# The first adaLN round and the first w_in blocks loaded in two halves, with four z tiles accumulating in two parts

### What does this kernel compute?

```python
c_act = jax.nn.silu(c)
mod = c_act @ w_ada[l] + b_ada[l]                      # (1024) @ (1024, 6144)
sh1, sc1, gt1, sh2, sc2, gt2 = jnp.split(mod, N_MOD, axis=-1)
h = modulate(rms_norm(x, g_mix[l]), sh1, sc1)          # rms_norm(x) * (1 + sc1) + sh1
z = h @ w_in[l]                                        # (512, 1024) @ (1024, 2048)
y_conv = conv_module(z[..., :1024], ...)               # a * sigmoid(g), 31 causal taps, layer norm, silu
y_sgu = chunked_sgu(z[..., 1024:], ...)
x = x + gt1 * (concatenate([y_conv, y_sgu]) @ w_out[l])
h = modulate(rms_norm(x, g_ffn[l]), sh2, sc2)
x = x + gt2 * hier_moe(h, ...)                         # top group of 4, then 2 of 8 experts; 32 experts
return rms_norm(x, g_final)
```

### Which lines change?

Round 0 of adaLN is split by output channel: units 0 to 3 bring the shift and scale of channels 0 to 511, units 4 to 7 those of channels 512 to 1023. Each unit is still 1 MB, but now holds four K chunks of 512 columns instead of one K chunk of 2048, and its matmuls accumulate in one group of 32 partitions. The w_in blocks of a and g come in two halves of four K chunks, one half after each half of round 0. Bias, transposes, a1 and the modulation of `h_t` are done per half. TensorE runs the first four K chunks of z0, z1 and z2 between the units of the second half, then the rest. Six loads of constants on ScalarE's queue move behind the first sigmoid. Besides the part shown, a few semaphores are dropped or reused, and `mod0_turned` becomes `mod0_half`.

```diff
                 r, k = n // KC, n % KC
-                sp.dma_start(ada_buf(b), ada_v[:, k, r * ROUND:(r + 1) * ROUND]).then_inc(ada_in[b], 16)
-
-            for n in range(KC):
-                ada_unit(n)
+                if r:
+                    dst, src = ada_buf(b), ada_v[:, k, r * ROUND:(r + 1) * ROUND]
+                else:
+
+                    half, v, k = n // T, n % 2, KC // 2 * (n // 2 % 2)
+                    dst = ada_buf(b).rearrange("p (k m) -> p k m", k=KC // 2)
+                    src = ada_v[:, k:k + KC // 2, v * D + half * HALF:v * D + half * HALF + HALF]
+                sp.dma_start(dst, src).then_inc(ada_in[b], 16)
+
+            def win_half(q, dst, first, late):
+                ks = slice(KC // 2 * late, KC // 2 * late + KC // 2)
+                sp.dma_start(dst[:, ks], win_dram[:, ks, first:first + CW]).then_inc((win_late if late else win_in)[q], 16)
+
             def win_block(q, dst, first):
                 sp.dma_start(dst, win_dram[:, :, first:first + CW]).then_inc(win_in[q], 16)
 
-            win_block(0, win_a, 0)
-            win_block(1, win_g, CW)
+            for late in range(2):
+                for n in range(T * late, T * late + T):
+                    ada_unit(n)
+                win_half(0, win_a, 0, late)
+                win_half(1, win_g, CW, late)
...
-                pool.dma_start(bada_sb[32 * q:32 * q + 1], bada_v[:, :, q, :]).then_inc(bada_in, 16)
+                at = 32 * (2 * (q % 2) + q // 2)
+                pool.dma_start(bada_sb[at:at + 1, 0:1], bada_v[:, 0:1, q, :]).then_inc(bada_in, 16)
+            for q in range(4):
+                pool.dma_start(bada_sb[32 * q:32 * q + 1, 1:ROUNDS], bada_v[:, 1:ROUNDS, q, :]).then_inc(bada_in, 16)
...
-            act.wait_ge(a1_ready, 1)
             act.wait_ge(xnt_ready_act, KC // 2)
             for k in range(1, KC, 2):
+                act.wait_ge(a1_ready, 2 * k // KC + 1)
...
                 for n in ((8, 9, 10), (11, 12), (13, 14), (15, 16, 17))[i]:
                     ada_scale(n)
+                if i == 0:
+                    load_consts()
...
+            def mod0_rows(h):
+
+                dve.wait_ge(ada_used, T * (h + 1))
+                part = slice(HD * h, HD * h + HD)
+                dve.tensor_tensor(mod0[part], ps[part, 4 + 2 * h, :], bada_sb[part, 0, :], ALU.add
+                                  ).then_inc(mod_rows_ready if h else mod0_half, 1)
+
+            def mod0_cols(h):
+
+                dve.wait_ge(conv_c_turned, 2 + h)
+                link(dve.tensor_copy(mod1_nat[:, :, T * h:T * h + T],
+                                     ps[:, 5, 0:T * HD].rearrange("p (j v m) -> p v j m", j=T, v=2)[:, :, :, 0]))
+                dve.wait_ge(conv_c_ready, 1)
+                dve.scalar_tensor_tensor(a1_col[:, T * h:T * h + T], mod1_nat[:, 1, T * h:T * h + T], 1.0,
+                                         conv_c[:, :, TAPS + 5 + h], ALU.add, ALU.mult).then_inc(a1_ready, 1)
+                dve.wait_ge(a1_ready, h + 1)
+                dve.wait_ge(xnt_ready_dve, KC // 2)
+                for k in range(T * h, T * h + T, 2):
+                    dve.tensor_scalar(h_t[:, k, :], h_t[:, k, :], a1_col[:, k:k + 1], mod1_nat[:, 0, k:k + 1],
+                                      ALU.mult, ALU.add).then_inc(h_dve, 1)
+
+            mod0_rows(0)
             dve.wait_ge(conv_c_turned, 1)
             dve.tensor_copy(conv_c[:], ps[:, 7, 0:CT * NV].rearrange("p (i n) -> p i n", i=CT)
                             ).then_inc(conv_c_ready, 1)
-            dve.wait_ge(mod0_turned, 1)
-            link(dve.tensor_copy(mod1_nat[:].rearrange("p v (h j) -> p (v h) j", h=2),
-                                 ps[:, 5, :].rearrange("p (j q m) -> p q j m", j=4, q=4)[:, :, :, 0]))
-            dve.wait_ge(conv_c_ready, 1)
-
-            dve.scalar_tensor_tensor(a1_col[:].rearrange("p (h j) -> p h j", h=2),
-                                     mod1_nat[:, 1, :].rearrange("p (h j) -> p h j", h=2), 1.0,
-                                     conv_c[:, :, TAPS + 5:TAPS + 7].rearrange("p j h -> p h j"),
-                                     ALU.add, ALU.mult).then_inc(a1_ready, 1)
-            dve.wait_ge(a1_ready, 1)
-            dve.wait_ge(xnt_ready_dve, KC // 2)
-            for k in range(0, KC, 2):
-                dve.tensor_scalar(h_t[:, k, :], h_t[:, k, :], a1_col[:, k:k + 1], mod1_nat[:, 0, k:k + 1],
-                                  ALU.mult, ALU.add).then_inc(h_dve, 1)
+            mod0_cols(0)
+            mod0_rows(1)
+            mod0_cols(1)
...
-            def ada(n, bank):
+            def ada(n):
 
                 pe.wait_ge(ada_in[ADA_BUF[n]], 16 * ADA_BUF[:n + 1].count(ADA_BUF[n]))
-                for q in range(4):
-                    last = pe.matmul(ps[32 * q:32 * q + 32, bank, :], c_rep[:, n, :],
-                                     ada_buf(ADA_BUF[n])[:, q * HALF:(q + 1) * HALF],
-                                     start=(n == 0), stop=(n == KC - 1))
+                half, v = n // T, n % 2
+                at = 32 * (2 * half + v)
+                for i in range(KC // 2):
+                    k = KC // 2 * (n // 2 % 2) + i
+                    last = pe.matmul(ps[at:at + 32, 4 + 2 * half, :], c_rep[:, k, :],
+                                     ada_buf(ADA_BUF[n])[:, i * HALF:(i + 1) * HALF],
+                                     start=(k == 0), stop=(k == KC - 1), skip_group_check=True)
                 last.then_inc(ada_used, 1)
+
+            def turn_mod0(h):
+                pe.wait_ge(mod_rows_ready if h else mod0_half, 1)
+                if h:
+                    pe.wait_ge(a1_ready, 1)
+                part = slice(HD * h, HD * h + HD)
+                for j in range(4):
+                    last = pe.transpose(ps[:, 5, j * HD:(j + 1) * HD], mod0[part, j * P:(j + 1) * P], ident[part, part])
+                last.then_inc(conv_c_turned, 1)
...
-                ada(t, 4)
+                ada(t)
...
-            for n in range(T, KC):
-                ada(n, 4)
...
+            turn_mod0(0)
+
+            def z_part(n, ks):
+
+                q, w, cols = n % 2, (win_a, win_g)[n % 2], n // 2
+                pe.wait_ge((win_late if ks[0] >= KC // 2 else win_in)[q], 16)
+                for k in ks:
+                    if n == 0:
+                        pe.wait_ge(h_act if k % 2 else h_dve, k // 2 + 1)
+                    last = pe.matmul(ps[:, n, :], w[:, k, cols * P:(cols + 1) * P], h_t[:, k, :],
+                                     start=(k == 0), stop=(k == KC - 1))
+                if ks[-1] == KC - 1:
+                    last.then_inc(z_done, 1)
+
+            early, late = range(0, KC // 2), range(KC // 2, KC)
+            z_part(0, early)
+            ada(4)
+            z_part(1, early)
+            for n in range(5, KC):
+                ada(n)
+            z_part(2, range(0, 2))
+            turn_mod0(1)
+            z_part(2, range(2, KC // 2))
+            z_part(0, late)
+            z_part(1, late)
+            z_part(3, early)
+            z_part(2, late)
+            z_part(3, late)
...
-            for n in range(4 * CT):
+            for n in range(4, 4 * CT):
```

More of the change, by code:

```diff
@@ L229, in build_block @@
         win_in = [sem(f"win_in_{n}") for n in "aguv"]
+        win_late = [sem(f"win_late_{n}") for n in "ag"]
         sgu_rows_in = sem("sgu_rows_in")
@@ L247, in build_block @@
         xnt_ready_act = sem("xnt_ready_act")
-        mod0_turned = sem("mod0_turned")
+        mod0_half = sem("mod0_half")
         ada_used = sem("ada_used")
@@ L297, in build_block @@
         c_exp_ready = sem("c_exp_ready")
-        diff_ready = sem("diff_ready")
         diff_exp = sem("diff_exp")
@@ L336, in build_block @@
         ov_scattered = sem("ov_scattered")
-        ov_passed = sem("ov_passed")
         passed_on = sem("passed_on")
@@ L644, in mod_cols, with load_consts @@
                         "o (p k) -> o p k", k=KC)).then_inc(mod_cols_in, 16)
-            act.wait_ge(a1_ready, 1)
             act.wait_ge(xnt_ready_act, KC // 2)
             for k in range(1, KC, 2):
+                act.wait_ge(a1_ready, 2 * k // KC + 1)
                 act.activation(h_t[:, k, :], h_t[:, k, :], ACT.Identity, bias=mod1_nat[:, 0, k:k + 1],
                                scale=a1_col[:, k:k + 1]).then_inc(h_act, 1)
-            for dst, src in (
+            def load_consts():
+              for dst, src in (
                 (w_sgu_raw, sgu_w[0].rearrange("h t s -> t h s")),
@@ L659, in _ @@
                 (b_router[:, G:NR], b_fine.rearrange("l g e -> l (g e)").to_broadcast([P, NE])),
-            ):
+              ):
                 act.dma_start(dst, src).then_inc(consts_in, 16)
@@ L762, in _ @@
             normed2(3)
-            act.wait_ge(diff_ready, T)
+            act.wait_ge(hot_ready, T)
             for t in range(T):
@@ L835, in mod_rows @@
             def mod_rows(r, rows, bank):
[L837 to L840, removed]
+                dve.wait_ge(ada_summed, r)
```

(14 more changed lines are left out.)

### What does the profiler show before the change?

How to read it: one execution, slowest core, us unless ns; L and a number is a source line. 1 busy time by engine, 2 the same in 40 slices (tenths; PEclk the granted TensorE clock), 3 DMA queues, 4 the chain that set the end, 5 groups by cost and what they waited for, 6 DMA issues and landing times. The chain is left out here.

```text
span 528.1 us, 7321 instructions
## 1 busy us (share of the span) xinstructions
PE 451.4 (85%) x2503; PEld 227.4 (43%) x2503; DVE 239.3 (45%) x485; ACT 189.8 (36%) x417; POOL 145.5 (28%) x129
## 2 busy tenths in 40 slices
PE   0859999899998999999899999169999999999700
PEld 0324444444334344565455555034555555555300
DVE  2130899999998432465412222112222222211247
ACT  6120433745332322325434444013444444444022
POOL 8000676699300000000323323102222223221100
PEclk9979999999999999997999999689999999999965
DMA  8999954558309990114699999999999999999575
GB/s 326 421 393 387 394 207 160 179 174 337 127 0 381 423 390 2 56 68 195 221 376 364 368 377 395 394 418 381 385 370 386 373 388 397 379 384 417 220 273 212
DMA packets 35195, 159.70 MB, mean 302 GB/s; under 512 B 6836, under 2 KB 8372, under 8 KB 19774
## 3 DMA queue, kind: packets, MB, share of 16 engines
q1 hardware_dynamic: 25952, 147.33, 72.3%
q0 software_dynamic: 5408, 8.43, 4.9%
q10 hardware_dynamic: 3774, 3.14, 1.8%
HBM read 154.94 MB, written 12.85 MB: 318 GB/s over the span
## 5 line engine op out<-in xcount | busy, mean ns | idle before, releaser
L1457 PE MATMUL ps<-ring,work 128*64 128x256 f32 x928 | 114.1, 398 | 3.9 <-ACT work L778 2.6
L778 ACT ACTIVATE work<-ps,mod_col,a_col 128x64 f32<-128x64 f32 x256 | 79.4, 416 | 97.9 <-PE ps L1449 97.9
L1257 PE MATMUL ps<-ring 128*128 128x512 f32 x192 | 85.3, 604 | 2.3 <-DMA ring<-in_w_in 2.3
L1457 PEld LDWEIGHTS ps<-ring,work 128*64 128x64 f32 x928 | 65.4, 137 | 41.1 <-issue 3.3
L884 DVE SCALAR_TENSOR_TENSOR ps<-ring,conv_c,ps 128x512 f32<-128x512 f32 x116 | 80.7, 750 | 1.2
L527 POOL TENSOR_TENSOR ring<-ring 128x2048 f32<-128x2048 f32 x14 | 64.3, 4593 | 55.9 <-ACT ring L666 54.6
L564 POOL DMA_INDIRECT y_rows<-work x32 | 33.8, 1055 | 140.3 <-DVE work L1099 133.0
L1090 DVE TENSOR_TENSOR work<-work,ps 128x128 f32<-128x128 f32 x32 | 9.3, 289 | 122.7 <-ACT work L784 122.7
L1469 PE MATMUL ps<-ring,work 128*64 128x512 f32 x256 | 60.4, 592 | 0.8 <-DVE work L1094 0.8
L1257 PEld LDWEIGHTS ps<-ring 128*128 128x128 f32 x192 | 36.8, 194 | 50.2 <-issue 45.9
L1349 PE MATMUL ps<-work 128*128 128x512 f32 x128 | 57.3, 598 | 0.5 <-DVE work L978 0.5
(11 more groups left out here) (205 smaller groups left out, 383.1 us busy)
## 6 DMA issues: line engine op xcount, KB each, us to landing
ring<-in_w_down SPq DMA_DIRECT2D x32, 1024.0 KB, 20.8
ring<-in_w_gate SPq DMA_DIRECT2D x28, 1024.0 KB, 19.0
ring<-in_w_up SPq DMA_DIRECT2D x28, 1024.0 KB, 21.6
ring<-in_w_ada SPq DMA_DIRECT2D x24, 1024.0 KB, 9.4
ring<-in_w_in SPq DMA_DIRECT2D x4, 2048.0 KB, 19.9
work<-in_w_out SPq DMA_DIRECT2D x1, 4096.0 KB, 15.9
work<-in_w_gate SPq DMA_DIRECT2D x4, 1024.0 KB, 19.2
work<-in_w_up SPq DMA_DIRECT2D x4, 1024.0 KB, 22.4
```

The source lines that it names most:

```text
L778: last = act.activation(dst[:, k, :], ps[:, bank, k * SLOTS:(k + 1) * SLOTS], ACT.Identity, bias=mod_col[:, 0, k:k + 1], scale=a2_col[:, k ...
L1257: last = pe.matmul(ps[:, bank, :], w[:, k, part], h_t[:, k, :], start=(k == 0), stop=(k == KC - 1))
L1457: last = pe.matmul(ps[SLOTS * j:SLOTS * (j + 1), bank, 0:2 * P].rearrange("p (g f) -> p g f", g=2), src[:, k, :], w[:, :, k, j, :], start= ...
```

### What were the times without the change?

| what | value |
|---|---|
| median of 3 runs | 532.06 us (530.0 to 535.52) |
| profiled execution's own time | 529.92 us |
| its span | 528.1 us |
| PE busy | 451.4 us (85%) |
| DVE busy | 239.3 us (45%) |
| ACT busy | 189.8 us (36%) |
| POOL busy | 145.5 us (28%) |
| mean DMA rate | 302 GB/s |

### What did the forecast say?

The prediction took TensorE to set the pace where the change acts. About 19 us reaching later stages, 17 without the low clock, were taken as 18 and added to 532 for 550 us, range 543 to 556.

### Did it help?

Run time went up by 3.3%.

The changed kernel takes 549.5 us (median of 4 runs, 549.1 to 551.58) against 532.59 us before (median of 4). The ratio is 1.0327, with a 95% interval of 1.0292 to 1.0362: slower by about 17 us. The profiled executions have spans of 547.3 and 528.1 us, 19.2 us apart. That is some 2 us more than between the medians, since the profiled execution of the kernel before (529.92 us) was a quick one. The mean granted clock is 0.947 against 0.949, so the clock as a whole isn't the reason.

The account below looks back on a forecast made before the run.

Parts of the forecast that it names:

- TensorE sets the pace where the change acts: From the first adaLN round to the convolution: TensorE is the limit, with z tiles from 37.45 us running with hardly a pause.
- A unit costs 8 x 0.43 = 3.4 us: First adaLN round: a w_ada unit's matmuls into one partition group follow each other, 3.4 us instead of 1.06.
- z0 begins near 40.4 us: Start of z0: first four units and transposes end at 35 us instead of 25, then copies and the a1 chain follow.
- z1 ends at 74 us, the convolution starts 21 us late: z0 to convolution: 72 instructions in 31 us, 1 us transposes, some 2 us low clock; convolution at 75 instead of 54.
- TensorE itself ends z3 18 us late: End of the z tiles: TensorE finishes z3 about 18 us later than before the change.
- The 2.16 us wait of VectorE for TensorE vanishes, so 19 us reach the stages behind: At 162.75 us, after the convolution: VectorE's wait goes, so about 19 us of delay reach later stages, which only shift.
- The forecast's other side: If one-group matmuls overlap: TensorE some 3 us ahead, convolution start unchanged, the 2.16 us wait gone, 530 us.

### Why was the prediction right, and where its steps were off?

The main cause of the 17 us is that the four matmuls of a w_ada unit now write one group of 32 PSUM partitions and run one after the other: 3.62 us per unit instead of 1.06. With the same split, the same bytes and the same early z work, but the matmuls spread over all four groups, the kernel took 534.8 us instead of 549.5, at 533.0 before the change. With the serial units but no early z work it took 541.7 us. With nothing but TensorE's order changed, so that two neighbouring units, which write different groups, follow each other, it took 544.6 us.

- "TensorE sets the pace where the change acts": right. After the change TensorE no longer waits for DMA in the first adaLN round once the first unit is in. The x transposes end at 34.75 us instead of 25.08, against 35 forecast.
- "A unit costs 8 x 0.43 = 3.4 us": right, 3.62 us measured, and 5.45 us for the first one at half pace (about 6 forecast). The Trainium skill, in "TensorE: Matmul & The Clock Gate", section "Why this matters for your kernels", says that matmuls with small outputs overlap when each output starts at another multiple of 32 PSUM partitions, and gives 2.38 times for three such tiles. The traces agree: four groups against one are 3.4 times here (3.62 / 1.06).
- "z0 begins near 40.4 us": 39.52 measured, against 37.45 before.
- "z1 ends at 74 us, the convolution starts 21 us late": mis-sized. It starts 16.9 us late (70.78 against 53.89 us). The term was 72 instructions in strict sequence, and 2 us for a lower clock. The three units 5, 6 and 7, of which the middle one goes to another group than its neighbours, took 7.11 us and not 3 x 3.4 = 10.3. The low clock cost 1.5 us: the first eight instructions of z0 took 5.22 us and the next eight 3.70 (granted clock 0.70 from 39.50 to 44.67 us). The 0.9 us of z0's start makes up most of the rest.
- "TensorE itself ends z3 18 us late": mis-sized for the same reasons. At the transposes of the spatial weights, which follow on z tiles without a pause, it is 13.5 us late (107.65 against 94.19 us).
- "The 2.16 us wait of VectorE for TensorE vanishes, so 19 us reach the stages behind": the 19 us came out (18.8 us at the end of the convolution stage, 19.2 in the span), but not by this step. With the convolution 16.9 us late, a vanished wait would have left 14.7. What the traces show instead is that each engine lost more time on the way.
- TensorE lost 5.3 us more, 3.2 by a longer wait and 2.1 by a low clock. Being less late than VectorE, it waits 4.69 us for VectorE's masked weights and starts the row sums at 120.24 us, 16.7 us late (103.54 before). Behind that idle stretch TensorE's granted clock is 0.50 (1.2 of 2.4 GHz) for the next 2 us and 0.86 on average for the 8.2 us after them: the row sums take 1.97 us instead of 1.09, the z tile behind them 8.31 instead of 7.13. TensorE is 18.76 us late from there on, and that is the shift at the end of the stage.
- VectorE lost 3.9 us more: the four centring passes of v took 10.3 us instead of 6.4. It came to its wait for TensorE 20.6 us late (the group of passes ahead of it starts at 178.44 us, against 157.86 before), and the wait fell from 2.16 to 0.35 us. So VectorE without any wait would have been 18.4 us late (20.6 - 2.2, an estimate), and taking away the low clock alone or the slower passes alone would have saved 0.4 us at most.

So the sum came out at 550 for a measured 549.5 us partly by luck: the serial units and their size were foreseen, but 4 us too much stood before the convolution, and neither TensorE's low clock behind the row sums' wait nor VectorE's slower centring passes were in it. The forecast of 19 us was met in the profiles; between the medians it is 17.

The profile's stretches of the changed kernel show the low clock (columns: stretch, length, busy us of each engine, then PEclk, DMA share and GB/s):

```profile
108.00:115.50 7.50, 7.50 (x23) 3.38 (x21) 7.50 (x12) 7.40 (x5) 4.97 (x4) 1.00 0.40 141
115.50:120.20 4.70, 0.05 (x1) 0.00 (x0) 4.70 (x9) 3.00 (x3) 4.58 (x4) 0.74 0.64 223
120.20:122.20 2.00, 1.96 (x17) 1.63 (x17) 2.00 (x4) 1.49 (x1) 1.86 (x2) 0.50 0.38 57
122.20:130.40 8.20, 8.20 (x20) 3.41 (x18) 8.16 (x14) 0.00 (x0) 7.80 (x2) 0.86 0.67 242
```

And TensorE's timeline of the kernel before in the same place, where the wait is 1.45 us and the clock holds (1.00 from 104 to 112 us), with VectorE's group of passes ahead of its wait:

```profile
94.19 1.04 PE L1309 MATMUL ps<-ident,work 128*128 128x128 f32 x8
...
103.54 1.09 PE L1322 MATMUL ps<-ring,ones 128*64 128x128 f32 x16 [1.45 <-DVE ring L932]
104.57 7.13 PE L1254 MATMUL ps<-ring 128*128 128x512 f32 x16
111.63 1.07 PE L1206 MATMUL ps<-ring,ones 128*32 128x512 f32 x8
...
157.86 2.72 DVE L884 SCALAR_TENSOR_TENSOR ps<-ring,conv_c,ps 128x512 f32<-128x512 f32 x4
```

This also answers why the split brings nothing even without the serial matmuls. With the matmuls spread over four groups z0 starts 7.9 us earlier than before the change (29.53 against 37.45), but the first gated tile comes at 53.72 us against 53.89: the same z work, the units and half of z2 all lie in front of it. TensorE has a lead of 3.6 us when it turns the spatial weights (90.58 against 94.19 us). It can't keep it, since it must wait there for VectorE, whose start hasn't moved. The wait grows from 1.45 to 4.69 us, the clock drops (0.50 behind it), and the lead turns into a lag of 2.2 us at the next adaLN sum (113.86 against 111.63). This kernel measured 1.0033 times the time before. The forecast's other side, 530 us if the matmuls overlapped after all, had the lead of 3 us and the unmoved convolution right, and missed this wait.

That the idle time brings the low clock is read from the five traces: it follows each of the three waits of 4.7 us at this place and neither of the two of 1.45 us (before the change, and with the serial units but no early z). No run kept TensorE busy there to prove it.

### What carries over to other kernels?

Before repacking the operands of narrow matmuls, look at which 32-partition groups the neighbouring instructions write: four groups in turn cost here what one matmul costs, four matmuls to one group cost 3.4 times that, and the count of instructions and bytes doesn't show it. In this kernel, starting TensorE earlier brought nothing while the engine it feeds got its first input no earlier: the lead ended at the next wait for that engine, and the idle stretch there cost more in clock than was left of the lead.

### What did the runs show of the hardware?

- Matmuls of two groups overlapped at the seam of two blocks of eight instructions by more than the last one, but not throughout. One block took 3.62 us, two 5.37, three 7.11, four 8.86: each further block adds 1.75 us, about half of its own time. The weight loads, one for each matmul instruction, show how. In the kernel where the last four units stand in one row, from 44.42 us on, they come singly, 0.43 us apart, until 45.73 us. From 46.16 us on they come in twos, with one more at the start of the second block: that block runs beside the last four instructions of the first.

```profile
45.30 0.11 PEld L1224 LDWEIGHTS ps<-ring 128*32 128x32 f32 x1 [0.32 <-issue]
45.73 0.11 PEld L1224 LDWEIGHTS ps<-ring 128*32 128x32 f32 x1 [0.32 <-issue]
46.16 0.14 PEld L1224 LDWEIGHTS ps<-ring 128*32 128x32 f32 x3 [0.32 <-issue]
46.59 0.14 PEld L1224 LDWEIGHTS ps<-ring 128*32 128x32 f32 x2 [0.29 <-issue]
```

- The Trainium skill, "TensorE: Matmul & The Clock Gate", section "The mechanism", has matmuls start and end strictly in program order. By that rule the second block could not start before the eighth instruction of the first, at 7 x 0.43 = 3.0 us, and two blocks would take some 6.6 us (3.0 + 3.62, an estimate). The 5.37 us measured are less, so here the measurement decides.
- A VectorE pass with both inputs in SBUF waited for GpSimd. The centring pass of 128x512 takes 0.69 us when GpSimd is idle, and took 4.91 us when it was issued at 137.91 us, just behind the start of a GpSimd addition that ran from 137.75 to 142.27 us; it ended at 142.82. The convolution's passes, with an operand in PSUM, kept their 0.75 us beside the same additions. The Trainium skill, "Advanced Engine Details and Errata", section "GPSIMD Details", says that GpSimd shares a read and a write interface with VectorE and conflicts with instructions that have two SBUF inputs; the trace agrees.
- How much is lost hangs on where in the addition the pass is issued. Over the five traces, fifteen of these passes were issued while an addition ran, and all of them ended 0.54 to 0.55 us after that addition. The four passes took 10.3 us after the change, 9.9 with neighbouring units in a row, 6.4 before, 6.4 with the serial units but no early z, and 6.2 with the matmuls spread over four groups.

Two GpSimd additions, each with the pass that waited for it, from the timeline of the changed kernel:

```profile
137.75 4.52 POOL L541 TENSOR_TENSOR ring<-ring 128x2048 f32<-128x2048 f32 x1
137.91 4.91 DVE L920 SCALAR_TENSOR_TENSOR ring<-ring 128x512 f32<-128x512 f32 x1
...
147.37 4.51 POOL L541 TENSOR_TENSOR ring<-ring 128x2048 f32<-128x2048 f32 x1
149.91 2.52 DVE L920 SCALAR_TENSOR_TENSOR ring<-ring 128x512 f32<-128x512 f32 x1
```
